# The seam between a dense mixer and the next layer's norm, taken token tile by token tile

**Trace summary.** The page is one execution under the profiler, slowest core; times in us unless marked ns, Lnnn a source line. Parts: engine busy times, 40 slices in busy tenths (PEclk is TensorE's granted clock), DMA queues, the critical chain, the costliest instruction groups (busy, mean ns, idle before and its releaser), DMA issues.

```text
span 1595.0 us, 21450 instructions
## 1 busy us (share of the span) xinstructions
PE 1531.6 (96%) x8077; PEld 1317.9 (83%) x8077; DVE 1255.6 (79%) x1020; ACT 1015.3 (64%) x880; POOL 66.9 (4%) x88
## 2 busy tenths in 40 slices
PE   6999999999899998999999999999999999999993
PEld 6987989999897887888888888888888888888883
DVE  5987656555677656888888888888888888888886
ACT  5444544434453646777777777777777777777774
POOL 3200023000020001000000000000000000000000
PEclk9999999999999998999999999999999999999997
DMA  9643559955442435999999999999999999999993
GB/s 348 225 160 109 172 161 329 355 179 177 157 151 78 163 115 213 380 371 377 394 379 358 395 376 368 396 376 364 394 371 372 396 367 374 395 378 368 394 369 139
DMA packets 211361, 476.07 MB, mean 298 GB/s; under 512 B 8081, under 2 KB 32834, under 8 KB 211312
## 3 DMA queue, kind: packets, MB, share of 16 engines
q1 hardware_dynamic: 203568, 448.82, 77.9%
q0 software_dynamic: 6304, 21.26, 4.0%
q10 hardware_dynamic: 1440, 5.31, 0.8%
HBM read 454.92 MB, written 20.45 MB: 298 GB/s over the span
## 4 chain that ended last, share of the span: by engine, by line
issue 61%; PE 31%; DVE 5%; ACT 2%; DMA 1%; POOL 0%; POOLq 0%; SPq 0%; DVEq 0%; ACTq 0%
PE bank L1525 6%; PE bank L1526 6%; PE bank L1527 6%; DVE w_lo L368 2%; DVE z L1059 1%; PE bank L1538 1%; PE bank L1540 1%; PE bank L1539 1%; PE bank L1798 1%; PE bank L1799 1%; PE bank L1800 1%; PE bank L1734 1%; PE bank L1750 1%; ACT w_hi L363 1%; PE bank L1498 1%
## 5 line engine op out<-in xcount | busy, mean ns | idle before, releaser
L368 DVE TENSOR_TENSOR w_lo<-raw,w_hi 128x2048 fp32r<-128x2048 f32 (+1 forms) x422 | 960.6, 2288 | 225.0 <-ACT w_hi L363 224.9
L363 ACT ACTIVATE w_hi<-raw 128x2048 fp32r<-128x2048 f32 (+1 forms) x422 | 806.8, 1914 | 253.5 <-PE bank L1887 105.5
L1885 PE MATMUL bank<-w_hi,xe_hi 128*128 128x512 f32 x896 | 355.2, 396 | 1.2 <-DVE w_lo L368 0.9
L1887 PE MATMUL bank<-w_hi,xe_lo 128*128 128x512 f32 x896 | 350.2, 391 | 0.0
L1886 PE MATMUL bank<-w_lo,xe_hi 128*128 128x512 f32 x896 | 349.8, 390 | 0.0
L1525 PE MATMUL bank<-act_hi,w_hi 128*128 128x256 f32 x816 | 235.0, 288 | 5.1 <-DVE act_lo L1000 2.5
L1526 PE MATMUL bank<-act_lo,w_hi 128*128 128x256 f32 x816 | 233.0, 286 | 0.0
L1527 PE MATMUL bank<-act_hi,w_lo 128*128 128x256 f32 x816 | 232.7, 285 | 0.0
L1885 PEld LDWEIGHTS bank<-w_hi,xe_hi 128*128 128x128 f32 x896 | 168.9, 188 | 37.6 <-DVE w_lo L368 4.1
L1887 PEld LDWEIGHTS bank<-w_hi,xe_lo 128*128 128x128 f32 x896 | 168.6, 188 | 36.1
L1886 PEld LDWEIGHTS bank<-w_lo,xe_hi 128*128 128x128 f32 x896 | 169.0, 189 | 33.7
(11 more groups left out here) (268 smaller groups left out, 1265.3 us busy)
## 6 DMA issues: line engine op xcount, KB each, us to landing
raw<-in_w_gu_moe_dram SPq DMA_DIRECT2D x227, 1024.0 KB, 7.6
raw<-in_w_down_moe_dram SPq DMA_DIRECT2D x112, 1024.0 KB, 7.5
raw<-in_w_gu_dense_dram SPq DMA_DIRECT2D x22, 1024.0 KB, 5.5
raw<-in_w_in_dram SPq DMA_DIRECT2D x16, 1024.0 KB, 8.6
raw<-in_w_down_dense_dram SPq DMA_DIRECT2D x11, 1024.0 KB, 5.1
x_sorted<-stat POOLq DMA_DIRECT2D x17, 512.0 KB, 12.4
raw<-in_w_mem_kv_dram SPq DMA_DIRECT2D x8, 1024.0 KB, 5.8
raw<-in_w_out_dram SPq DMA_DIRECT2D x8, 1024.0 KB, 4.8
```

The source lines that it names most:

```text
L363: nc.scalar.activation(w_hi[q % SPLIT][:, 0:n], raw[q % RAW][:, 0:n], ACT.Copy).then_inc(hi_done, 1)
L368: nc.vector.tensor_tensor(w_lo[q % SPLIT][:, 0:n], raw[q % RAW][:, 0:n], w_hi[q % SPLIT][:, 0:n].bitcast(F32), ALU.subtract).then_inc(lo_d ...
L1885: mm(dst, xe_hi[:, kk, :], hi[:, k, :], start=kk == 0, stop=False)
L1887: ins = mm(dst, xe_lo[:, kk, :], hi[:, k, :], start=False, stop=kk == KD - 1)
```

**Old kernel.**

| | us |
|---|---|
| median of 3 runs | 1594.22 (1592.65 to 1594.51) |
| the profiled execution, its time | 1596.78 |
| the profiled execution, its span | 1595.0 |
| TensorE busy | 1531.6 (96%) |
| VectorE busy | 1255.6 (79%) |
| ScalarE busy | 1015.3 (64%) |
| granted TensorE clock, mean | 0.979 |

**Reference program.**

```python
SEQ, D_MODEL, D_FF = 256, 1024, 2816          # one batch, fp32
def rms_norm(x, g):
    return x * lax.rsqrt(jnp.mean(x * x, axis=-1, keepdims=True) + EPS) * g
def swiglu(h, w_gu, w_down):
    g, u = jnp.split(h @ w_gu, 2, axis=-1)
    return (jax.nn.silu(g) * u) @ w_down
for l in range(2):
    x = x + mixer_block(rms_norm(x, mix_norm_g[l]), w_in[l], ...)
    x = x + memory_cross_attention(rms_norm(x, xattn_norm_g[l]), mem_k, mem_v, w_q[l], w_o[l])
    h = rms_norm(x, ffn_norm_g[l])
    if l % 2 == 0:
        x = x + swiglu(h, w_gu_dense[l // 2], w_down_dense[l // 2])
    else:
        x = x + moe_swiglu(h, w_router[l // 2], w_gu_moe[l // 2], w_down_moe[l // 2])
return rms_norm(x, final_norm_g)
```

**Change tried.** The four banks of the last down step are finished in the order tile 0 (both halves), tile 1 (both halves), and each is announced. ScalarE squares both tiles (before: tile 0 only) and takes one root for each tile; its table load for the root stands ahead of the high split of the second `w_in` piece. VectorE no longer makes that piece's low split before the adds, but behind the norm; it sums, inverts and applies the gains tile by tile. TensorE's transposes and the splits of `xn` go by tile, then by half. The first `w_in` product waits for three of the four low splits instead of two.

```diff
--- before.py
+++ after.py
@@ -92,7 +92,7 @@
 MOE0 = BASE[1]["end"][0]
 
 LEAN = (2, 3, 5, 6)
-SQUARED = {n: sum(4 if m in LEAN else 2 for m in range(n)) for n in range(8)}
+SQUARED = {n: sum(4 if m in LEAN + (4,) else 2 for m in range(n)) for n in range(8)}
 NE_PIECE = 6 * CE
 
 
@@ -248,7 +248,8 @@
         s_x = [sem(f"x_in{t}") for t in range(NT)]
         s_mem, s_cst, s_rows, s_wr, s_pw = (sem(n) for n in ("mem_in", "cst_in", "rows_in", "wr_in", "poolw_in"))
         conf_silu = sem("conf_silu")
-        ffn_half = sem("ffn_first_half")
+        ffn_part, tile1_added = sem("ffn_quarter"), sem("ffn_second_tile_added")
+        tile0_ss, tile0_sd = sem("first_tile_ss"), sem("first_tile_sd")
         group_a, out_half = sem("out_pool_sconv"), sem("out_first_half")
         diags, conv_pe, conv_act = sem("diags"), sem("conv_pe"), sem("conv_act")
         squared, res_added = sem("squared"), sem("res_added")
@@ -576,8 +577,26 @@
                 q0, n0 = BASE[layer]["win"]
                 norm_i = 0 if layer == 0 else 4
                 if layer:
-                    norm(4)
-                norm_split(norm_i)
+                    for t in range(NT):
+                        for c in range(2):
+                            if t == 0:
+                                act.wait_ge(res_added, 2 * (4 - 2) + c + 1)
+                            else:
+                                act.wait_ge(tile1_added, c + 1)
+                            cols = slice(c * 512, (c + 1) * 512)
+                            nc.scalar.activation(xn[:, t, cols], res[:, t, cols], ACT.Square,
+                                                 accum_out=part[:, t, c:c + 1]).then_inc(squared, 1)
+                        act.wait_ge(norm_ss if t else tile0_ss, 5 if t else 1)
+                        nc.scalar.activation(sd[:, t:t + 1], ss[:, t:t + 1], ACT.Sqrt, scale=1.0 / D,
+                                             bias=eps_col).then_inc(norm_sd if t else tile0_sd, 1)
+                    for t in range(NT):
+                        for g in range(2):
+                            act.wait_ge(norm_t, 4 * 4 + 2 * t + g + 1)
+                            nc.scalar.activation(act_hi[:, 4 * g:4 * g + 4, t * P:(t + 1) * P],
+                                                 bank[4 + 2 * g + t][:, :].rearrange("p (k s) -> p k s", k=4),
+                                                 ACT.Copy).then_inc(norm_hi, 1)
+                else:
+                    norm_split(norm_i)
                 taps_made = [0]
 
                 def diagonals(n):
@@ -827,6 +846,8 @@
                         if j >= 2:
                             act.wait_ge(used, q0 + ffn_piece("down", j - 2) + 1)
                         nc.scalar.activation(f_hi[j % 2][:, :], f_a[j % 2][:, :], ACT.Copy).then_inc(f_ahi, 1)
+                    hi_upto(q0 + N_FFN - 2 + AHEAD)
+                    preload(ACT.Sqrt)
                     hi_upto(q0 + N_FFN - 1 + AHEAD)
 
             act.wait_ge(norm_r, len(LEAN))
@@ -1005,12 +1026,6 @@
 
                 dve.wait_ge(pair_free[n % 2], n // 2 + 1)
 
-            def add_half(c, banks):
-
-                cols = slice(c * 512, (c + 1) * 512)
-                nc.vector.tensor_tensor(res[:, 0, cols], banks[0][:, :], res[:, 0, cols], ALU.add).then_inc(res_added, 1)
-                return nc.vector.tensor_tensor(res[:, 1, cols], banks[1][:, :], res[:, 1, cols], ALU.add)
-
             nc.vector.memset(eps_col, EPS).then_inc(eps_set, 1)
             dve.wait_ge(s_x[1], 16)
             norm(0, landed=s_x[0])
@@ -1022,8 +1037,6 @@
                 norm_i = 0
                 if layer:
                     norm_i = 4
-                    norm(4)
-                    norm_split(4)
                 lo_upto(q0 + 1 + AHEAD)
                 if layer == 0:
                     norm(1, v, s_mem)
@@ -1342,15 +1355,44 @@
                         dve.wait_ge(f_ahi, j + 1)
                         nc.vector.tensor_tensor(f_lo[j % 2][:, :], f_a[j % 2][:, :], f_hi[j % 2][:, :].bitcast(F32),
                                                 ALU.subtract).then_inc(f_alo, 1)
-                    lo_upto(q0 + N_FFN - 1 + AHEAD)
+                    lo_upto(q0 + N_FFN - 2 + AHEAD)
+
+                    def ffn_added(t, c):
+                        cols = slice(c * 512, (c + 1) * 512)
+                        return nc.vector.tensor_tensor(res[:, t, cols], bank[4 + 2 * t + c][:, :], res[:, t, cols], ALU.add)
+
+                    def normed_half(t, c):
+                        cols = slice(c * 512, (c + 1) * 512)
+                        nc.vector.scalar_tensor_tensor(out=xn[:, t, cols], in0=res[:, t, cols], scalar=rstd[:, t:t + 1],
+                                                       in1=gain[:, cols], op0=ALU.mult, op1=ALU.mult).then_inc(norm_x, 1)
+
                     for c in range(2):
-                        if c == 0:
-                            dve.wait_ge(ffn_half, 1)
-                        else:
-                            dve.wait_ge(used, q0 + N_FFN)
-                        link(add_half(c, (bank[4 + c], bank[6 + c])))
-                        last = square(res, c)
-                    dve.wait_ge(chain, last)
+                        dve.wait_ge(ffn_part, c + 1)
+                        ffn_added(0, c).then_inc(res_added, 1)
+                    dve.wait_ge(squared, SQUARED[4] + 2)
+                    nc.vector.tensor_tensor(ss[:, 0:1], part[:, 0, 0:1], part[:, 0, 1:2], ALU.add).then_inc(tile0_ss, 1)
+                    dve.wait_ge(ffn_part, 3)
+                    ffn_added(1, 0).then_inc(tile1_added, 1)
+                    dve.wait_ge(tile0_sd, 1)
+                    link(nc.vector.reciprocal(rstd[:, 0:1], sd[:, 0:1]))
+                    dve.wait_ge(s_gain, 16 * 4)
+                    normed_half(0, 0)
+                    dve.wait_ge(used, q0 + N_FFN)
+                    ffn_added(1, 1).then_inc(tile1_added, 1)
+                    normed_half(0, 1)
+                    dve.wait_ge(squared, SQUARED[4] + 4)
+                    nc.vector.tensor_tensor(ss[:, 1:2], part[:, 1, 0:1], part[:, 1, 1:2], ALU.add).then_inc(norm_ss, 1)
+                    dve.wait_ge(norm_sd, 4 + 1)
+                    link(nc.vector.reciprocal(rstd[:, 1:2], sd[:, 1:2]))
+                    for c in range(2):
+                        normed_half(1, c)
+                    for t in range(NT):
+                        for g in range(2):
+                            dve.wait_ge(norm_hi, 4 * 4 + 2 * t + g + 1)
+                            nc.vector.tensor_tensor(act_lo[:, 4 * g:4 * g + 4, t * P:(t + 1) * P],
+                                                    bank[4 + 2 * g + t][:, :].rearrange("p (k s) -> p k s", k=4),
+                                                    act_hi[:, 4 * g:4 * g + 4, t * P:(t + 1) * P].bitcast(F32),
+                                                    ALU.subtract).then_inc(norm_lo, 1)
 
             dve.wait_ge(logits_t, 1)
             nc.vector.tensor_copy(logit[:, :], bank[4][0:E, 0:S]).then_inc(logits_copied, 1)
@@ -1499,6 +1541,16 @@
                                                       xn[:, t, kk * P:(kk + 1) * P], ident)
                         ins.then_inc(norm_t, 1)
 
+            def tile_transpose(n):
+                for t in range(NT):
+                    for g in range(2):
+                        pe.wait_ge(norm_x, 4 * n + 2 * t + g + 1)
+                        for k in range(4):
+                            kk = 4 * g + k
+                            ins = nc.tensor.transpose(bank[4 + 2 * g + t][:, k * P:(k + 1) * P],
+                                                      xn[:, t, kk * P:(kk + 1) * P], ident)
+                        ins.then_inc(norm_t, 1)
+
             def on_all(dst, col):
 
                 for t in range(NT):
@@ -1558,7 +1610,7 @@
                             between()
                         q = q0 + 2 * c + half
                         if norm_i is not None and c == 0:
-                            pe.wait_ge(norm_lo, 4 * norm_i + 2 * half + 2)
+                            pe.wait_ge(norm_lo, 4 * norm_i + (4 if half else 3 if norm_i == 4 else 2))
                         if how == "columns":
                             columns(q, pair[n % 2], 4 * half, 4, 4, half == 0, half == 1)
                         else:
@@ -1569,7 +1621,7 @@
             for layer in range(2):
                 norm_i = 0 if layer == 0 else 4
                 if layer:
-                    norm_transpose(4)
+                    tile_transpose(4)
                 def col_sum(dst, src, blocks, by=ones):
 
                     for i, b in enumerate(blocks):
@@ -1787,19 +1839,19 @@
                     def down(j):
                         hi, lo = take(q0 + ffn_piece("down", j), 2)
                         pe.wait_ge(f_alo, j + 1)
-                        for c in range(2):
+                        order = [(t, c) for c in range(2) for t in range(NT)]
```

(22 more changed lines are left out.)

**Estimate beforehand.** The prediction took TensorE's waiting on the second layer's first norm to set the time at the seam. An earlier product, 1.4 us, plus cheaper transposes and matmuls, 0.4 us, made 1.8 us: 1592.4 us, range 1590.3 to 1594.8.

**Outcome.** New time over old: 0.9976, so close to no change.

| | before | after |
|---|---|---|
| median us (runs) | 1594.40 (15) | 1589.73 (15) |
| lowest to highest | 1588.16 to 1597.11 | 1588.06 to 1593.43 |
| ratio, 95% interval | | 0.9976 [0.9965, 0.9987] |
| the profiled execution, time and span | 1596.78, 1595.0 | 1589.73, 1587.9 |
| its granted clock, mean | 0.979 | 0.981 |

The ratio means 3.8 us less (2.1 to 5.6). Single executions of one kernel spread by up to 9 us, far more than the forecast effect, so the two profiled executions, 7.1 us apart, are not to be read as the effect.

A forecast was written before the change was run, and what follows sets the result against it.

The forecast's parts named there:

- the seam: Between the layers: only the second layer's first norm feeds TensorE, so its waiting sets the time; 1.8 us to gain.
- The chain at the seam: VectorE, last down step to transposes: adds behind a weight split; moving it ends tile 1's gains at 421.6, not 423.6 us.
- The start of the product: Second layer's first product: needs tile 1's first four blocks, split by about 423.6; starts 423.7 instead of 425.08, 1.4 us.
- The clock at the seam: TensorE's transposes and first six product matmuls, at half clock before, may get cheaper: an estimated 0.4 us more.
- strongest way to the other side: Lower clock some 4 us into the product, 13 more slow matmuls, mixer waits of a few us: 1597.8 us.
- TensorE is nearly full afterwards, so the gain should last: Behind the seam: TensorE has little idle time, so the 1.8 us won there should remain in the total.
- the side that had 0.12: Whole kernel: the outcome faster by over 0.2%, given a chance of 0.12.

**Why the direction was right and the size was not.**

**The main cause.** The change made the kernel 3.8 us faster (interval 2.1 to 5.6). About 1.0 us of that is won at the seam that was changed. The rest, some 2.8 us with the same width of interval, is TensorE's clock in the second layer's mixer, 70 us later, on code that was not touched: in the trace of before the granted clock is 0.5 (1.2 GHz) from 491.2 to 498.0 us, behind a wait of 1.34 us; in the trace after, behind a wait just as long, it stays at 1.00. That the seam is not needed for a gain of this size is shown by the kernel before with nothing but 1.0 us of useless matmuls added behind the seam, wait and all the rest kept: it got 3.5 us faster (1.8 to 5.3), with its mean granted clock up from 0.979 to 0.983, as the changed kernel's. It reached the changed kernel's time by coming 1 us later to that wait, while the changed kernel comes 1 us earlier. With that wait filled with useless matmuls, the kernel before got 2.7 us faster (1.3 to 4.3), while the same filling gave the changed kernel nothing. That run alone does not part the wait from its place, as the filling also moved what follows by 0.8 us; but the changed kernel with the wait filled met that place at the same distance as the kernel before (72.5 us behind the last down matmul) and kept its clock. So in these traces the spell needs the wait, and it hangs on where the wait falls in time. That the spell is where the gain lies rests on one trace of each kernel: the stretch from the wait to the first expert matmul is 127.0 us in the kernel before and 122.2 to 124.2 us in all nine others, and what lies behind it differs by under 2 us.

**The clock in all executions.** The mean granted clock of an execution and its time go together in the kernel before: of 76 executions, the 7 under 1590 us had 0.984 or 0.985, the 63 over 1593 us had 0.980 or less. After the change the mean is 0.983. The fastest executions of both kernels are equally fast, 1588.1 us; the change mostly made those with much time at the lower clock rarer. The Trainium skill, "TensorE: Matmul & The Clock Gate", Part 1, says that the activity window behind the gate runs freely, so that the same kernel shows different numbers of slow matmuls from one run to the next. The spread here agrees, one kernel with means from 0.977 to 0.985; that a free-running window is the reason is shown by no run here.

**The chain at the seam: right.** The prediction took VectorE's weight split ahead of the adds, and the chain behind it, for the path. It is: the adds of tile 0 started 3.66 us before the last down matmul does (predicted 3.6), and the last gains ended 4.3 us after its start (predicted 4.7, in the kernel before 6.7). Undoing that part of the change alone, the split put back ahead of the adds and the table load behind the high split, put the gains' end back to 6.4 us.

**The start of the product: right in kind, too small.** Predicted 1.4 us sooner, measured 1.93 (6.22 us after the last down matmul instead of 8.15). The transposes ran at the upper clock, four in 0.66 us where sixteen had taken 3.68, and VectorE's four splits followed one another without a gap.

**The clock at the seam: wrong sign.** The prediction gave 0.4 us for transposes and six product matmuls that might be no longer slow. The transposes were fast, but the clock fell later, at 422.2 us, when the product had just begun, and seventeen of its matmuls ran 0.21 us apart instead of 0.12 where five had. That gave back 0.9 of the 1.9 us. The prediction had named this effect as its strongest way to the other side: a lower clock some 4 us into the product and 13 more slow matmuls, where 3.6 us and 12 were measured. With the order by tiles kept and the weight split put back ahead of the adds it was worse, low until 427.5 us, and the seam was 1.8 us longer than in the kernel before.

**The step that failed: the sum ends at the seam.** The sum of 1.4 us for the earlier product and 0.4 us for the clock, 1.8 us, came with "TensorE is nearly full afterwards, so the gain should last". Full was true, and the gain did last, but what a full TensorE does in a microsecond depends on its clock, and the forecast held that fixed. What was measured is 1.0 us at the seam and some 2.8 us from the clock in the mixer, a term that the sum did not have. The trace of the kernel before showed the exposed place beforehand, a granted clock of 0.66 with TensorE busy all through:

```profile
490.00:500.00 10.00, 10.00 (x40) 8.39 (x39) 4.10 (x12) 1.28 (x3) 0.00 (x0) 0.66 0.01 2
```

The Trainium skill, "TensorE: Matmul & The Clock Gate", Terms, puts the loss at the time below full clock times one minus the granted share. By that rule the 6.8 us at half clock in the mixer are an estimate of 3.4 us. The two traces agree: from the small matmuls behind the wait to the first matmul of the mixer's output product it is 13.48 us in the kernel before (489.46 to 502.94) and 10.14 after (487.31 to 497.45), 3.3 us. The other 0.9 us of the 4.2 us up to the first expert matmul lie behind the mixer's convolution, and I cannot assign them.

**The forecast as a whole.** 1592.4 us was forecast, with 1590.3 to 1594.8 around it and 0.84 on a change within 0.2%. Measured is 0.24% less, 1590.4 us by the ratio and 1589.7 by the median: twice the size, at the range's edge, and on the side that had 0.12. That a gain came out clear of the noise at all is for the most part luck: the seam's 1.0 us alone would have been 1593.2 us, too little to be told from the spread of the executions, and the larger part came from a place that the prediction had not looked at.

**What stays open.** Why this wait costs the clock at one place in time and not 1 us sooner or later is not shown by these runs, only that it does. The place is not a time since the start: the small matmuls behind the wait start at 485.2, 488.4 and 489.5 us in the traces with the spell, and at 487.3, 487.9, 488.7 and 491.5 in those with the wait and without it. Counted from the end of the low clock at the seam the two kinds part, 62.1 to 63.1 us with the spell and 61.1, 61.7, 64.0 and 65.1 without, but that is one trace of each kernel and was read afterwards. All eight edited kernels beside the changed one were measured ahead of the kernel before, seven of them beyond their intervals, so it may well be the kernel before that stands at a bad place; no kernel was run with an edit that leaves the distance to that wait as it is. A shift of 1.9 us was less good than 1.0 (2.1 against 3.5 us, intervals that overlap). Whether a shift of the changed kernel would bring its spell back was not settled: the extra work meant for that was absorbed by the wait. How the 2.8 us divide between this spell and a shorter one of 3.4 us some 25 to 30 us later, which the traces of both kernels have and those of six others do not, is open as well.

**What to carry to other kernels.**

Before forecasting a microsecond in a kernel that TensorE bounds, list the windows whose granted clock is under 1.00 and the short waits ahead of them: each is a term of the sum that a change upstream can switch, as 1 us did here. After such a change, compare distances between the same two instructions in both traces, so that a gain at the changed place is told from one that only came with the shift. If a kernel gets faster by more than its changed stretch did, run the old kernel with a microsecond of useless work in front: if that is as good, the gain belongs to the clock and not to the change, and a later edit upstream may take it away again. Whether filling such a wait makes it safe was not tried beyond the two kernels here, where it cost nothing that could be measured.

**What was not expected of the hardware.**

- More work made a kernel faster: eight extra matmuls, 1.0 us, took 3.5 us off, and sixteen, 1.9 us, took 2.1 us off.
- A wait of 1.34 us was followed by 6.8 us at half clock in one trace, by 3.4 us in two others (1.35 us of waiting with the weight split moved alone, 1.12 us in the changed kernel with extra matmuls), and by none in the changed kernel with the same 1.34 us.
- The clock can fall behind the waiting and not in it: in the changed kernel TensorE waited four times between 416 and 422 us with the clock at 1.00 all that time, which then went to 0.50 at 422.2 us, when the product had it fully busy. In the kernel before it fell inside a wait, at 419.5 us, 2.2 us after the last down matmul had ended.
- The point where the last down step ends moved by 3.9 us between executions of the same code up to there: its last matmul starts at 415.79, 413.04 and 416.96 us in the changed kernel and its two variants with matmuls added further on.
- An fp32 matmul of 256 columns shows as two rows of 0.22 us, an fp32r one as one row, 0.12 us apart.
